# One streaming encoder layer on one core: VectorE's side work behind pairs of attention items, and ScalarE's next exponential between two copies

**Trace summary.** The page is one execution under the profiler, slowest core; times in us unless marked ns, Lnnn a source line. Parts: engine busy times, 40 slices in busy tenths (PEclk is TensorE's granted clock), DMA queues, the critical chain, the costliest instruction groups (busy, mean ns, idle before and its releaser), DMA issues. The chain is left out here.

```text
span 3384.6 us, 35758 instructions
## 1 busy us (share of the span) xinstructions
PE 2957.3 (87%) x10191; PEld 1649.7 (49%) x10191; DVE 2398.4 (71%) x4846; ACT 1204.6 (36%) x3117; POOL 1548.0 (46%) x1180
## 2 busy tenths in 40 slices
PE   8989989766697998876788899999989999999993
PEld 5755655443444555433444555544444545545551
DVE  0121477787777867887767777777778787888887
ACT  0241233474633434775653332222222222322221
POOL 0000066655664677876878643323333333333330
PEclk9978999887798999897799999999999999999996
DMA  4566699868699999557689999999999999999994
GB/s 148 192 247 203 215 337 336 310 220 273 226 357 389 385 337 348 157 176 221 173 280 329 334 388 416 415 415 415 415 416 415 415 414 415 410 408 413 415 407 178
DMA packets 374853, 1096.91 MB, mean 324 GB/s; under 512 B 91616, under 2 KB 209344, under 8 KB 288512
## 3 DMA queue, kind: packets, MB, share of 16 engines
q0 software_dynamic: 164784, 750.26, 58.7%
q1 hardware_dynamic: 176800, 303.85, 25.3%
q10 hardware_dynamic: 33072, 40.51, 3.4%
HBM read 1031.18 MB, written 62.23 MB: 323 GB/s over the span
## 5 line engine op out<-in xcount | busy, mean ns | idle before, releaser
L459 POOL DMA_INDIRECT expert_rows<-in_experts,picked_index x525 | 620.7, 1182 | 881.9 <-DVE ff_sum L613 756.2
L601 DVE SCALAR_TENSOR_TENSOR expert_rows<-expert_rows,h_tile 128x1024 f32<-128x1024 f32 x557 | 679.3, 1220 | 236.1 <-DMA expert_rows<-in_experts,picked_index 217.6
L482 POOL DMA_INDIRECT gates_by_expert<-dense_gate,gate_address x384 | 680.7, 1773 | 164.0 <-issue 116.5
L1829 PE MATMUL dense_out_ps<-dense_value_rows,dense_weights 128*128 128x512 f32 x1536 | 697.1, 604 | 63.4 <-DVE dense_weights L1907 63.4
L613 DVE SCALAR_TENSOR_TENSOR ff_sum<-expert_rows,coefficients,ff_sum 128x1024 f32<-128x1024 f32 x557 | 712.9, 1280 | 29.3 <-ACT coefficients L564 28.1
L1840 PE MATMUL dense_act_ps<-dense_hT,key_columns 128*128 128x384 f32 x2048 | 683.1, 487 | 5.8 <-issue 3.5
L1840 PEld LDWEIGHTS dense_act_ps<-dense_hT,key_columns 128*128 128x128 f32 x2048 | 389.1, 190 | 306.7 <-issue 55.9
L1829 PEld LDWEIGHTS dense_out_ps<-dense_value_rows,dense_weights 128*128 128x128 f32 x1536 | 294.8, 193 | 422.7 <-issue 314.7
L870 PE MATMUL proj_ps<-xT,w_in_block 128*128 128x384 f32 (+1 forms) x1392 | 421.8, 466 | 29.2 <-PEq L1640 16.1
L558 ACT ACTIVATE activated<-dots 128x1 f32<-128x1 f32 (+1 forms) x629 | 125.9, 200 | 883.6 <-DVE expert_rows L601 653.1
L870 PEld LDWEIGHTS proj_ps<-xT,w_in_block 128*128 128x128 f32 x1392 | 268.0, 193 | 182.4 <-issue 35.6
(11 more groups left out here) (199 smaller groups left out, 3228.2 us busy)
## 6 DMA issues: line engine op xcount, KB each, us to landing
key_columns<-in_key_columns SPq DMA_DIRECT2D x128, 512.0 KB
dense_value_rows<-in_experts SPq DMA_DIRECT2D x128, 512.0 KB
gates_by_expert<-zeros POOLq DMA_DIRECT2D x12, 2048.0 KB, 21.9
wq_half<-in_peer_wq SPq DMA_DIRECT2D x48, 512.0 KB
dense_gates<-gates_by_expert SPq DMA_DIRECT2D x128, 192.0 KB
w_in_block<-in_w_in ACTq DMA_DIRECT2D x18, 1024.0 KB
w_in_block<-in_w_in SPq DMA_DIRECT2D x18, 1024.0 KB
w_out<-in_w_out SPq DMA_DIRECT2D x24, 512.0 KB, 7.2
```

The source lines that it names most:

```text
L459: pool.indirect_dma_start(to, None, self.a["experts"], bass.IndirectOffsetOnAxis(ap=index[:, k:k + 1], axis=0)).then_inc(got, 16)
L482: pool.indirect_dma_start(self.a["gates_by_expert"], bass.IndirectOffsetOnAxis(ap=self.flat[i][:, k:k + 1], axis=0), self.dgate[i][:, k:k ...
L601: dve.scalar_tensor_tensor(place, place, 1.0, self.h[n % 2][:], ALU.mult, ALU.mult, accum_out=self.dots[:, s % TOPK:s % TOPK + 1]).then_in ...
L1829: mm = nc.tensor.matmul(out[d][:, 512 * half:512 * (half + 1)], w[e % AB][:, P * d:P * (d + 1)], vals[e % VB][:, 512 * half:512 * (half + ...
```

**Starting point.**

| Stretch | from, us | us | PE busy | DVE busy | ACT busy | POOL busy | PEclk |
|---|---|---|---|---|---|---|---|
| all before group 1's stick | 0.00 | 646.40 | 576.66 | 254.68 | 177.84 | 171.55 | 0.94 |
| group 1, stick | 646.40 | 127.20 | 87.78 | 102.80 | 91.69 | 72.12 | 0.83 |
| group 1, mla_project | 773.60 | 48.50 | 31.91 | 34.11 | 25.07 | 23.81 | 0.86 |
| group 1, mla | 822.10 | 109.90 | 73.43 | 83.61 | 72.03 | 77.23 | 0.72 |
| merge, scores, project | 932.00 | 404.90 | 368.51 | 312.26 | 149.10 | 257.17 | 0.96 |
| group 2, stick | 1336.90 | 186.40 | 140.21 | 153.53 | 142.28 | 147.59 | 0.88 |
| group 2, mla_project | 1523.30 | 44.70 | 31.91 | 31.80 | 24.57 | 25.31 | 0.91 |
| group 2, mla | 1568.00 | 163.00 | 110.75 | 119.57 | 100.80 | 136.43 | 0.77 |
| merge, scores | 1731.00 | 224.00 | 191.48 | 165.53 | 82.63 | 169.22 | 0.92 |
| dense | 1955.00 | 1429.00 | 1344.61 | 1140.48 | 338.56 | 467.53 | 0.97 |

**Computes.**

```
# stick-breaking attention, strictly causal, 8 heads of 64
z = q k^T / 8
log_one_minus = where(k_pos < q_pos, log_sigmoid(-z), 0)
suffix = reverse_cumsum(log_one_minus) - log_one_minus     # over later keys
o_a = exp(log_sigmoid(z) + suffix) v                       # masked

# MLA, causal by chunks of 64, 8 heads of 64 + 32 rotary
o_b = softmax(where(mask, q_nope k_nope^T + q_pe k_pe^T, -1e30)) v

h = LayerNorm(ALPHA x + (sig(g_a) (o_a w_oa) + sig(g_b) (o_b w_ob)) w_out)
# experts: per token and head the 16 best of 128 x 128 key pairs
ff = sum_k softmax(top)_k * gelu(h . u[expert_k]) * v[expert_k]
y = LayerNorm(ALPHA h + ff)
```

**Patch.** Two edits, with no instruction added or taken away. In the stick stages VectorE's bg.dve is called only after odd items, up to the share that the odd item had before. In the mla stages ScalarE's exponential of item t is issued, where item t-1 has two parts, between the copies of these two parts, with its waits and its table load; where item t-1 has one part, it stays ahead of it. Group 0 has no side work and no item with two parts, so nothing moves there.

```diff
--- before.py
+++ after.py
@@ -1091,7 +1091,8 @@
                         else:
                             dve.wait_ge(rest_done, rest_upto(t - 2))
                             nc.vector.tensor_tensor(out[:, cols], own, rest[(t - 2) % R][:, cols], ALU.add).then_inc(rest_done, 1)
-                bg.dve(min(1.0, (t + 1) / N))
+                if t % 2:
+                    bg.dve(min(1.0, (t + 1) / N))
 
 
 def mla_project(nc, mem, a, m, f, g, bg):
@@ -1357,24 +1358,29 @@
 
         @block.scalar
         def _(act):
+            def exponential(t):
+                i, h = items[t]
+                r = rows_of(i)
+                nk = keys_of(i)[1]
+                act.wait_ge(nm_done, t + 1)
+                if t >= 2:
+                    act.wait_ge(t_done, copies_before[t - 1])
+                bg.exp_ln(act)
+                nc.scalar.activation(p[t % 2][0:r, 0:nk], sp[t % 3][0:r, 0:nk], ACT.Exp, bias=nm[0:r, t:t + 1],
+                                     scale=-1.0, accum_out=rs[0:r, t:t + 1]).then_inc(p_done, 1)
+
             for t in range(N + 2):
-                if t < N:
-                    i, h = items[t]
-                    r = rows_of(i)
-                    nk = keys_of(i)[1]
-                    act.wait_ge(nm_done, t + 1)
-                    if t >= 2:
-                        act.wait_ge(t_done, copies_before[t - 1])
-                    bg.exp_ln(act)
-                    nc.scalar.activation(p[t % 2][0:r, 0:nk], sp[t % 3][0:r, 0:nk], ACT.Exp, bias=nm[0:r, t:t + 1],
-                                         scale=-1.0, accum_out=rs[0:r, t:t + 1]).then_inc(p_done, 1)
                 n = t - 1
+                if t < N and not (0 <= n and len(parts(items[n][0])) > 1):
+                    exponential(t)
                 if 0 <= n < N:
                     i, h = items[n]
                     r = rows_of(i)
                     if n >= 3:
                         act.wait_ge(av_done, (n - 3) // 2 + 1)
                     for y, part in enumerate(parts(i)):
+                        if y == 1 and t < N:
+                            exponential(t)
                         act.wait_ge(t_done, copies_before[n] + y + 1)
                         if i < TILES:
                             nc.scalar.copy(pT[n % 3][:, 512 * y:512 * y + P * len(part)], tp[:, 0:P * len(part)]).then_inc(t_copied, 1)
```

**Effect.** Faster: a run takes 0.75% less time than it did.

The changed kernel takes 3361.81 us (median of 6 runs, 3357.83 to 3368.38) against 3386.11 for the kernel before; the ratio is 0.9925 [0.9914, 0.9936]. On a second chip it is 0.9927 [0.9913, 0.994]. The forecast was 3358. The profiled execution has a span of 3360.6 us, 24.0 less. The table gives the length of each stage for one profiled execution of each kernel. A length runs from TensorE's first instruction in the stage to the first large product of the next stage, in the lines of the kernel before L1200 behind stick and L1546 behind mla. So it takes in the first 7.5 to 8.3 us of mla_project, and 0.6 of merge.

A forecast was written before the change was run, and what follows sets the result against it. No engine was taken to fill the four attention stages; waits end them, though GpSimd has no long pause in group 2's mla. Terms 9.3, 5.5, 10.7 and 3.5 make 29.0 us, from 3386.4 to 3357.4, so 3358; range 3343 to 3379.

The forecast's parts named there:

- Group 1's stick stage, −9.3: VectorE's two later waits for ScalarE's logarithm, 4.72 and 4.6 us, vanish once rows stand behind the pair.
- Group 2's stick stage, −5.5: VectorE's waits for the logarithm shrink by 3.70, 0.6 and 1.2 us; bounds nothing and −18.2.
- The first wait, 3.70: Group 2's stick stage: VectorE's wait following a boundary where rows stood between the copies; claimed to vanish.
- the 4.7 with no releaser: Group 2's stick stage: a VectorE wait with no cause in the profile, its rows already behind an odd item; stays.
- the second, 5.13: Group 2's stick stage: VectorE's wait mostly stays, as ScalarE has a softmax and two table loads first; 0.6 us goes.
- the four small ones: Group 2's stick stage: VectorE's other four waits for the logarithm, 4.7 us together; a quarter, 1.2, goes.
- Group 1's mla stage, −10.7: Earlier part-0 copies remove 8.7 of 9.1 us of VectorE's waits for scores, and 2.0 at the stage's end.
- The estimate of 3363 by the Trainium skill's page: Group 1's mla stage: four table loads between copies each hold the second copy 1.4 us longer, 5.5 in all.
- Group 2's mla stage, −3.5: VectorE and GpSimd set the middle's pace, so nothing there; at the end 3.3 us from copies and 0.2 from turning.
- At the end the last three items' part-0 copies pass the exponentials: Group 2's mla stage end: three copies each gain an exponential's 1.11 us, 3.3 in all.
- The side work gives part of it back: Rival: lumped row batches free GpSimd's buffers later, so group 2's 9.0 us are lost, 3367; chance 0.25.
- ScalarE's exponential tied to TensorE's turning: Slower rival: group 2's mla exponential waits behind the part-0 copy and turning, 24 us over 12 pairs, 3396; chance 0.06.

The follow-up runs named there:

- dve_only: Kernel before with only VectorE's edit in the stick stages (bg.dve called only after odd items): ratio 0.9952 to the kernel before.
- act_only: Kernel before with only ScalarE's edit in the mla stages (exponential issued between the two copies): ratio 0.9955 to the kernel before.
- after_b: The changed kernel run once more, unaltered, on one chip with the version keeping the old order in group 2: ratio 0.9927 to the kernel before.
- act_g1_b: The changed kernel with ScalarE's old order kept in group 2's mla stage, run again: ratio 0.9914 to the kernel before.

**Why the prediction was right, and where it was not.**

**Group 1's stick stage, −9.3: right in place and size.** Both waits for the logarithm went, and the stage is 9.7 shorter. dve_only shows it alone: 126.29.

**Group 2's stick stage, −5.5: right in place, too small.** It came to −8.0 here and −7.3 in dve_only. The first wait, 3.70, went, and the 4.7 with no releaser stayed (4.07), both as forecast. Mis-sized were the others: of the second, 5.13, 2.7 went where 0.6 was forecast, and of the four small ones 2.8 where it was 1.2. In all 9.9 of these 18.2 us of waits went; the one at the start grew by 1.4.

**Group 1's mla stage, −10.7: right.** The waits for scores went, all 9.1 of them, and −11.7 was measured: 9.0 up to VectorE's last minimum, where 8.7 was forecast, and 2.7 behind it, where it was 2.0. act_only shows 98.69 alone. (The bound of 13.0, for 9.1 and twice 2.0, should read 13.1; the forecast doesn't use it.) The table load between two copies took its 1.28 us, and the exponential began 1.30 after the load's start. Of the changed kernel's 236 loads 142 begin within 0.1 us of the end of the instruction before, and the instruction behind begins within 0.1 us of the load's end. So the drain of 1380 ns that the Trainium skill ("ScalarE: Activation LUTs", What ACT_TABLE_LOAD costs) adds to a switch isn't seen here either. The estimate of 3363 by the Trainium skill's page was 1 us from the median, but not by its cause, for the stage that it spoke of gained more than forecast.

**Group 2's mla stage, −3.5: wrong, it was +1.7 to +4.5.** The failed step is "At the end the last three items' part-0 copies pass the exponentials". The step ahead of it, that VectorE and GpSimd set the pace in the middle, was right, but it should have been taken to the end of the stage: the last rows are fetched by the same full list. The fetch whose row VectorE waits for last, and this row; before:

```profile
1689.43 1.64 POOL L459 DMA_INDIRECT expert_rows<-in_experts,picked_index  x1 [0.30 <-issue]
...
1695.65 1.22 DVE L601 SCALAR_TENSOR_TENSOR expert_rows<-expert_rows,h_tile 128x1024 f32<-128x1024 f32 x1 [4.26 <-DMA expert_rows<-in_experts,picked_index]
```

After:

```profile
1664.62 1.65 POOL L459 DMA_INDIRECT expert_rows<-in_experts,picked_index  x1 [0.30 <-issue]
...
1672.28 1.23 DVE L601 SCALAR_TENSOR_TENSOR expert_rows<-expert_rows,h_tile 128x1024 f32<-128x1024 f32 x1 [5.70 <-DMA expert_rows<-in_experts,picked_index]
```

The length of the stage has three parts here: up to the end of this fetch, from there to the row, and the rest.

| Execution | order in group 2 | to the fetch's end | to the row | the rest |
|---|---|---|---|---|
| before | old | 123.00 | 4.58 | 35.97 |
| changed | new | 126.45 | 6.01 | 35.59 |
| after_b | new | 126.27 | 4.80 | 34.15 |
| act_g1_b | old | 126.37 | 4.59 | 34.77 |

So of the +4.5 the list made 3.4 and one late transfer 1.4, and the rest gave back 0.4. This rest, in which 3.5 were to go, is 34.15 to 35.59 in the three executions with the full list and the new order and 34.62 to 35.97 in the four with the old one: it did not shrink. The copies do pass the exponentials, but the exponentials then stand behind them:

```profile
1688.79 0.58 ACT L1386 COPY probsT<-mla_ps_turned 128x512 f32<-128x512 f32 x1 [3.33 <-PE mla_ps_turned L1342]
```

This copy of part 0 waits 3.33 us for TensorE's turning, and the last two exponentials start 3.28 and 3.26 us after their minima, where it was 2.06 and 1.82. Since the old order is found with the longer list too, the lengthening is not shown to be the edit's doing.

GpSimd meets the other engines at a stage's end only with its instruction stream: in the seven executions with the full list the last instruction of this stage's list ends 6.5 to 10.0 us after merge's first product. What binds the stage is the last fetch that VectorE waits for.

**The rivals.** "The side work gives part of it back" was right about the engine, GpSimd, and about the stage. It gave the wrong reason, later buffers: GpSimd waited no longer for them, its own instructions took longer. "ScalarE's exponential tied to TensorE's turning" is excluded for the stage as a whole: with room on the list the new order is the faster one. At the stage's end its mechanism shows, in the two exponentials above. The three gains make 29.3 us, by chance close to the 29.0 of the forecast with its fourth term; the measured total, 24 to 25, lacks the fourth.

**What to carry to other kernels.**

Look for side work that stands between two halves of what another engine waits for as a whole; behind the second half it is hidden by the same work as before. Before crediting an edit in a stage, look for an engine whose instructions follow each other at one constant gap: its list may be the stage's length, whatever the waits of the others are called. Whether it is, only taking work off the list shows. And two executions of a stage that differ by some microseconds are no verdict on an edit, even when three kernels in a row agree; take away the suspected bound and look whether the sign stays.

**What the runs showed of the hardware.**

GpSimd's indirect transfers have no fixed duration: the same 27 fetches of one stage took a mean of 1044 to 1147 ns with the full list of scatters and 1008 to 1242 (26 to 28 fetches) with the shorter one, the scatters 1624 to 1811, and a list without pauses is longer by as much. Where they begin decides: a fetch that begins while VectorE's `scalar_tensor_tensor` of 1024 f32 columns runs ends 0.84 to 0.89 us after it (52 of the 53 fetches over 1.1 us), a scatter 1.41 to 1.50 us (162 of the 166 over 1.7 us); the other fetches take 0.97 to 1.10 us. Cutting these instructions to an eighth of their columns, one of the two at a time, made GpSimd's busy time in the stage 5 to 6% less. Through what the two engines meet, these runs do not tell.
